# An S5 scan block: a block of matmuls, a diagonal update and a weight load put at other places in their engines' order

## The edit

Three places. The first product of the diagonal update of slice 0 moves on VectorE from ahead of the scan of slice 1 to between its up-sweep and its down-sweep. On TensorE `start_state(1)` goes ahead of `make_kern(0)`, and `inputs(3)` and `turn_bl(2)` go behind `make_kern(1)` and ahead of `within_chunks(0)` and `across_chunks(0)`. In SyncE's queue `load_glu(0)`, the load of the first gate weights, goes from the head to the end of the pass n = 6.

```diff
@@ block.sync
             for n in range(KT):
-                if n == KT - 2:
-                    load_glu(0)
                 if n == 0:
                     put_u(2)
                 else:
@@
                     put_u(n + 2)
                 if n + 4 < KT:
                     load_w(n + 4)
+                if n == KT - 2:
+                    load_glu(0)
             load_glu(1)
@@ block.tensor
             inputs(2, (0, 1))
+            start_state(1)
             make_kern(0)
-            start_state(1)
-            inputs(3, (0, 1))
             for n in range(1, KT):
                 if n >= 2:
                     start_state(n)
                 make_kern(n)
+                if n == 1:
+                    inputs(n + 2, (0, 1))
+                    turn_bl(n + 1)
                 within_chunks(n - 1)
                 across_chunks(n - 1)
                 if 2 <= n < KT - 2:
                     inputs(n + 2, (0, 1))
-                if n < KT - 1:
+                if 2 <= n < KT - 1:
                     turn_bl(n + 1)
@@ block.vector, scan
-                if n >= 2:
+                if n == 1:
+                    turned_diagonal(0)
+                elif n >= 2:
                     turned_diagonal(n)
@@ block.vector
                 make_cl_in_psum(v, n)
-                if n == 1:
-                    turned_diagonal(0)
                 scan(n)
```

## The computation

```python
def s5_mixer(x, w_in, ..., d_skip, w_glu, b_glu, w_out):
    u = x @ w_in
    y = s5_direction(u, ...) + flip(s5_direction(flip(u), ...))
    y = gelu(y + d_skip * u)
    y = y * sigmoid(y @ w_glu + b_glu)
    return y @ w_out

def s5_direction(u, ...):
    bu = einsum('lbgh,gph->lbgp', u, b_bar)
    _, h = associative_scan(combine, (a, bu))
    return einsum('ghp,lbgp->lbgh', c, h).real
```

## Baseline

| | before |
|---|---|
| median of 3 runs | 2891.47 us (2887.71 to 2895.3) |
| profiled execution, its time | 2895.3 us |
| profiled execution, its span | 2893.5 us |
| PE, DVE, ACT, POOL busy over the span | 92%, 49%, 19%, 21% |
| 100 to 150 us: PE, DVE, POOL busy | 31.94, 35.52, 41.04 us |
| 200 to 250 us: PE, DVE, POOL busy | 42.73, 46.17, 43.55 us |
| 250 to 300 us: PE, DVE, POOL busy | 33.87, 47.05, 44.88 us |
| load of 512 KB of `s5_w_in`, issue to landing | 4.9 us |

### Profiler output for the unedited kernel

The page is one execution under the profiler, slowest core; times in us unless marked ns, Lnnn a source line. Parts: engine busy times, 40 slices in busy tenths (PEclk is TensorE's granted clock), DMA queues, the critical chain, the costliest instruction groups (busy, mean ns, idle before and its releaser), DMA issues. The chain is left out here.

```text
span 2893.5 us, 35029 instructions
## 1 busy us (share of the span) xinstructions
PE 2668.3 (92%) x13476; PEld 2229.2 (77%) x13476; DVE 1422.0 (49%) x2579; ACT 555.3 (19%) x825; POOL 618.9 (21%) x448
## 2 busy tenths in 40 slices
PE   6786889999999999978999999995899999999996
PEld 5676678788888888767888888885778888888875
DVE  8699526523332232463666766666472232333227
ACT  3224232211111111012322222320211111111110
POOL 2969211111112111111111111100111111111210
PEclk8898899999999999989999999996999999999998
DMA  4333223121111111021011011100511112111101
GB/s 133 85 104 100 78 74 131 58 59 44 43 43 43 58 43 58 8 72 37 23 37 37 22 36 29 36 7 0 185 57 50 44 43 58 43 43 43 43 15 58
DMA packets 207701, 157.96 MB, mean 55 GB/s; under 512 B 15616, under 2 KB 189824, under 8 KB 206720
## 3 DMA queue, kind: packets, MB, share of 16 engines
q1 hardware_dynamic: 207616, 156.81, 17.8%
HBM read 139.02 MB, written 17.76 MB: 54 GB/s over the span
## 5 line engine op out<-in xcount | busy, mean ns | idle before, releaser
L588 DVE TENSOR_TENSOR h<-h,ps 128x512 f32<-128x512 f32 x320 | 219.6, 686 | 201.2 <-PE ps L365 200.9
L347 PE MATMUL ps<-aT_hi,w_hi 128*128 128x512 f32 x704 | 278.4, 395 | 3.2 <-DVE aT_lo L561 3.2
L347 PE MATMUL ps<-aT_hi,w_lo 128*128 128x512 f32 x704 | 276.6, 393 | 0.0
L347 PE MATMUL ps<-aT_lo,w_hi 128*128 128x512 f32 x704 | 274.4, 390 | 0.0
L1738 PE MATMUL ps<-aT_hi,w_hi 128*128 128x512 f32 x640 | 258.4, 404 | 1.7 <-PEq L241 1.7
L1738 PE MATMUL ps<-aT_hi,w_lo 128*128 128x512 f32 x640 | 251.6, 393 | 0.0
L1738 PE MATMUL ps<-aT_lo,w_hi 128*128 128x512 f32 x640 | 250.9, 392 | 0.0
L1710 POOL TENSOR_TENSOR w_lo<-w_raw,w_hi 128x1024 fp32r<-128x1024 f32 x38 | 93.0, 2454 | 578.2 <-ACT w_hi L62 578.2
L571 DVE TENSOR_TENSOR s5o_act_out<-s5o_act_out,ps 128x512 f32<-128x512 f32 x44 | 30.2, 687 | 351.5 <-ACT s5o_act_out L460 351.5
L571 DVE TENSOR_TENSOR hgo_act_out<-hgo_act_out,ps 128x512 f32<-128x512 f32 x44 | 30.2, 687 | 349.9 <-ACT hgo_act_out L460 349.9
L1771 PE MATMUL ps<-hg_q_decayed,hg_k_used 128*128 128x128 f32 x896 | 128.7, 302 | 34.7 <-DVE hg_scores L2062 31.9
(11 more groups left out here) (325 smaller groups left out, 5951.2 us busy)
## 6 DMA issues: line engine op xcount, KB each, us to landing
w_raw<-in_ffn_w_in_dram SPq DMA_DIRECT2D x44, 512.0 KB, 5.1
w_raw<-in_hg_w_in_dram SPq DMA_DIRECT2D x40, 512.0 KB, 3.9
s5o_raw<-in_ffn_w_in_dram SPq DMA_DIRECT2D x22, 512.0 KB, 5.0
s5o_raw<-in_ffn_w_out_dram SPq DMA_DIRECT2D x11, 1024.0 KB, 5.0
hgo_raw<-in_ffn_w_in_dram SPq DMA_DIRECT2D x22, 512.0 KB, 5.0
hgo_raw<-in_ffn_w_out_dram SPq DMA_DIRECT2D x11, 1024.0 KB, 5.0
h<-in_x_dram SPq DMA_DIRECT2D x4, 1024.0 KB, 9.0
s_w_raw<-in_s_w_in_dram SPq DMA_DIRECT2D x8, 512.0 KB, 4.9
```

Source lines behind the costliest of these rows:

```text
L347: ins = t.matmul(ps[:, 2 * b + a, :], w[q][:, a, kk, :], x[:, kk, rows], start=(kk == 0 and m == 0), stop=(kk == KT - 1 and m == 2))
L588: v.tensor_tensor(part, part, ps[:, 4 + m % 4, :], ALU.add).then_inc(S["out_acc"], 1)
```

## Measured

Slower: a run takes 1.0% more time than it did.

| | before | changed |
|---|---|---|
| median | 2889.59 us (2886.97 to 2895.3, 4 runs) | 2921.15 us (2916.95 to 2922.3, 4 runs) |
| profiled execution, its span | 2893.5 us | 2916.9 us |
| ratio to before | | 1.010 (95% interval 1.0087 to 1.0112) |

The change makes the kernel slower by 31.6 us between the medians. In all, 13 executions of the changed kernel lie between 2915.14 and 2922.30 us, with a mean of 2919.18; the ratio of 1.010 stands for 29 us (25 to 32), and the 31.6 us are at the upper end of that. The first group of lines is the timeline of the changed kernel, from the copy of state 0 to the scan of slice 2, and answers to the earlier trace rows.

A forecast was written before the change was run, and what follows sets the result against it. The prediction took VectorE to bound the block from slice 2 on. It added 8 us for the start and 15 us for the gate weights, +23 us, to forecast 2914 us, 8 times in 10 between 2902 and 2922.

The forecast's parts named there:

- scan 1 would start earlier and nothing would come of it: Start of the block: scan 1 begins near 91 instead of 94.75 us, but scan 2's wait of 11.87 us swallows the gain.
- the late diagonal and the moved matmuls would delay slice 0's output and by it scan 2 by 8 us: Start of the block: diagonal ready near 104 us, slice 0's output ends near 128 instead of 116, scan 2 8 us later.
- the delay would go through the slices to the end: From slice 2 on: VectorE bounds the block, so whatever delays a scan there delays the end.
- the late gate load would hold ScalarE, and through it state 7: Pass 6: gate weights land at 294.5 us, ScalarE's split holds up its queue, state 7 starts 17 us later, near 305.8.
- Scan 7, forecast 14.7 us late: VectorE, behind state 7: scan 7, reached only at 294.4 us before, loses 14.7 us.
- the end of the block, 15 us in the sum: Output and gate chain behind state 7 and scan 7: loses 14 to 17 us, entered in the sum as 15.
- The sum: Whole kernel: 8 us from the start plus 15 from the gate weights, +23 us, 2914 us; slower 0.90.

## Looking back

### Why the prediction was right, and where its sizes were off

**The cause.** The changed kernel took 2921.15 us against 2889.59, 1.010 times as long. Two delays come of it, each passed on by an engine's fixed order. The larger is the load of the first gate weights, put behind the last Toeplitz DMAs of pass 6: alone it cost 16.4 us (2907.58 against 2891.22), since ScalarE stood 20.06 us at its split of these weights with the copies for the next slice queued behind. The smaller is the order at the start of the block, which alone cost 8.5 us (2899.7 against 2891.22), since TensorE stood some 10 us for the late diagonal and the outputs of slice 0 were queued behind it. Their ratios, 1.006 (1.0044 to 1.0075) and 1.0037 (1.0023 to 1.0051), multiply to 1.0097, so within the noise the two make the whole; the medians alone add up to 24.9 of 31.6 us. In what follows the end of the block is ScalarE's first split in the next block, at 416.53 us in the trace before.

**That scan 1 would start earlier and nothing would come of it: right.** It started 3.2 us earlier, at 91.53 instead of 94.75 us. Scan 2 had already waited 11.87 us for a chain that leads by way of slice 0's output, its store and the regrouping queued behind it, and that chain does not pass through scan 1's start. In the timeline of the kernel before the regrouping and the start of state 2 stand so:

```profile
127.31 4.14 SPq L888 DMA_DIRECT2D s_u_grp<-s_scratch_u  x8
...
133.46 1.76 PE L1050 MATMUL ps<-s_u_grp,s_min 128*64 128x128 f32 x14 [14.49 <-DMA s_u_grp<-s_scratch_u]
```

No kernel had the earlier scan without the later diagonal, so that the gain is worth nothing is read from these waits and not measured by itself.

**That the late diagonal and the moved matmuls would delay slice 0's output and by it scan 2 by 8 us: the mechanism right, the size too small.** `make_kern(1)` ran at 105.76 us, 10.39 us after TensorE had fallen idle, and scan 2 came 11.6 us later in the changed kernel and 9.4 us later with the start changed alone. With the diagonal put back ahead of scan 1, and TensorE's new order kept, scan 2 was 5.0 us late, because `turn_bl(2)`, now ahead of slice 0's outputs, waits for GpSimd until 115.54; with `inputs(3)` put back ahead of `make_kern(1)`, 6.8 us; with `start_state(1)` moved ahead of `make_kern(0)` and the late diagonal alone, 3.5 us. So no single edit makes it: the diagonal holds `make_kern(1)` and the Toeplitz rows, and what was queued behind `make_kern(1)` ahead of slice 0's outputs passes the delay on. These shares come from one trace each, and the intervals of the four ratios overlap in part (1.0023 to 1.0051 for the whole start, 1.001 to 1.0028, 1.0015 to 1.0033 and 1.0002 to 1.002 for the three parts), so how the delay splits among the three is less sure than the delay itself.

The 8 us were 1.4 us short with the start changed alone and 3.6 us short in the changed kernel. With the start alone the diagonal was ready at 103.83, where the forecast had 104, and slice 0's output ended at 129.35 instead of 128: the miss lies in the matmuls behind the diagonal, which were counted at the durations they had in the kernel before. After 10.39 us of idle time `make_kern(1)` took 1.93 us instead of 1.08, in both kernels. Ahead of the second half of `turn_bl(2)` TensorE stood once more, 2.26 us for ScalarE's copies, and the output matmuls inside the chunks behind it took 3.58 us in the changed kernel and 2.67 with the start alone, instead of 2.02. In the changed kernel the diagonal was late too, ready at 105.54: `start_state(1)` took 5.38 us instead of 3.71, and the second half of scan 1 had to wait for it. The mean granted clock of the changed kernel was 0.53 from 100 to 110 us and 0.71 from 105 to 115, where it had been 1.00 in both. The busy times by stretch, kernel before and then changed kernel (PE, PEld, DVE, ACT and POOL busy, granted clock, DMA share, GB/s), show it; the stretches overlap:

```profile
95.00:105.00 10.00, 10.00 (x66) 8.30 (x61) 9.66 (x19) 0.00 (x0) 9.37 (x13) 1.00 0.45 107
100.00:110.00 10.00, 8.65 (x66) 6.75 (x64) 9.35 (x38) 1.29 (x4) 9.37 (x13) 1.00 0.13 37
105.00:115.00 10.00, 8.39 (x110) 7.30 (x109) 9.38 (x38) 3.17 (x7) 9.61 (x9) 1.00 0.00 0
```

```profile
95.00:105.00 10.00, 0.37 (x16) 0.10 (x4) 9.54 (x28) 1.12 (x4) 9.37 (x13) 0.78 0.00 1
100.00:110.00 10.00, 4.24 (x38) 3.41 (x39) 9.35 (x41) 0.42 (x2) 9.37 (x13) 0.53 0.12 30
105.00:115.00 10.00, 9.24 (x58) 7.47 (x59) 9.56 (x30) 0.53 (x3) 9.59 (x9) 0.71 0.47 119
```

TensorE was idle from 95.4 to 105.8 us in the changed kernel. A granted clock of 0.53 means that most of the stretch from 100 to 110 us was at the lower of its two levels, 1.2 GHz, and the first matmuls behind the idle time ran there: those of `inputs(3)` took 0.63 us each up to 109.9 us and 0.39 us from 111.0 on. The Trainium skill, "TensorE: Matmul & The Clock Gate", section "What's actually happening", says that an idle array falls to 1.2 GHz and comes back to 2.4 GHz under load; these rows agree.

**That the delay would go through the slices to the end: right.** With the start alone it was 9.4 us at scan 2, 9.6 us at scan 6 and 8.4 us at the end of the block. Between scans 2 and 6 of the kernel before VectorE's longest wait was 2.1 us, so there was no slack to take it in.

**That the late gate load would hold ScalarE, and through it state 7: right, and near in size.** State 7 was forecast 17 us late; with the load moved alone it was 17.7 us late, after a wait of 20.06 us on ScalarE. Scan 7, forecast 14.7 us late, was 15.8 us late, and the end of the block, 15 us in the sum, 16.9 us. In each of the three, 1.5 us stood already at scan 6, ahead of the late load, so its own share was 16.2, 14.3 and 15.4 us. The proof that the wait's place is the cause is the kernel that keeps the late load and only puts ScalarE's split of these weights behind the copy of the states: 2892.27 us, 1.0004 times the kernel before (0.9995 to 1.0014). The Trainium skill, "PSUM — Partial Sum Buffer", section "Engine vs sequencer instructions", calls the queues of ScalarE, VectorE and GpSimd strictly first in, first out. The traces agree: in those 20 us ScalarE did nothing, and in the kernel with the split put later the copy that had stood behind it ran 1 us after the one before, at 272.67 us.

**The sum.** Forecast were 8 us for the start and 15 us for the load; in the trace of the changed kernel the start made 13.2 us and the load 16.3 us, and the median was 2921.15 us, inside the range of 2902 to 2922 but close to its upper end. So the start was the term that was too small. Of its 13.2 us, 9.6 us also stand in the run with the start alone, which is the same program up to that point. The other 3.5 us differ between two executions of the same instructions, which lie 2.2 us apart at scan 2 and 1.0, 2.2, 3.6 and 3.5 us at scans 3 to 6. Of the 2.2 us, 1.7 stood at the diagonal and go with the granted clock (starting state 1 took 5.38 us at 0.83 in one and 3.71 us at 1.00 in the other); what makes the rest stays open.

### What to carry to other kernels

A load may be issued late if its first reader stands late too: look not at the engine that needs the data in the end, but at the in-order engine that touches it first, and at all that is queued behind that touch. A short instruction that releases other engines (here a diagonal of 0.4 us) that is put behind a sweep of some 13 us can hold up all that those engines have queued behind it; judge such a move by the consumers' queues, not by the producer's. When TensorE is made to idle some 10 us, count the matmuls behind it at the durations that the trace shows after such a wait, and not at those from the middle of a busy stretch.

### What the runs showed of the hardware

After 10.4 and 10.7 us of idle time the same 32 small matmuls took 1.93 us instead of 1.08, in the changed kernel and in the one with its start alone; behind a wait of 10.33 us 16 transposes took 3.83 us, where their two halves began 1.41 us apart in the kernel before and took 1.09 and 1.14. Such a price is not fixed by the length of the wait: behind waits of 4.14 and 4.18 us the same 32 small matmuls took 1.93 us for slice 0 in the kernel before and 1.21 us for slice 1 in the one with TensorE's new order and the early diagonal. Two executions of the same instructions met the clock's changes at different points: from 85 to 95 us the mean granted clock was 0.83 in the changed kernel and 1.00 in the one with its start alone, and the 64 matmuls that start state 1 took 5.38 us in the first and 3.71 in the second.
